# Expert blocks of 32 tokens on four column tiles in place of 64 on two, in one streaming encoder step

## The chip, the cores and the metric

The kernel runs on one core of a Trainium2 chip. Its time is what the device takes for one execution, in microseconds (us). The profile is one more execution, taken by the hardware profiler; its own span and time are given beside the timed runs.

## The reference

One inference step of a one-layer encoder for 512 prompt and 8 x 16 = 128 sample tokens, 640 in all, of width 1024, in fp32. A token mixer (differential attention and a recurrent branch) comes first, then a mixture of experts, then a norm. What matters here is the second:

```python
combine = jnp.sum(jax.nn.one_hot(e_ids, N_EXPERTS) * w_sel[..., None], axis=1)   # 2 experts a token
for e in range(N_EXPERTS):                                                       # 16 experts
    h = jax.nn.silu(xt @ lp['w1'][e]) * (xt @ lp['w3'][e])                       # 1024 -> 512, twice
    y = y + combine[:, e:e + 1] * (h @ lp['w2'][e])                              # 512 -> 1024
```

A group of four experts is chosen for each token, and two experts in the group. So 1280 rows (token, expert) are to be computed.

## The kernel before

The mixer takes the span up to about 737 us, the output projection and the routing go on up to 844. Only the routing's last part and the expert stage behind it are touched.

**Routing.** Vector operations on all tokens find each row's rank in its expert. The rows of an expert are laid into blocks of SLOT = 64; every expert has at least one block. `ovc[e]` is the number of an expert's further blocks, `ovp` a running sum of them. With thresholds (`steps`, MAXOV + 1 of them) it is counted how many blocks an expert needs and in which one a row lies. A matmul (L1453) inverts this: `idxt` holds, for each block in a column, which row pieces of the normed tokens in DRAM (`xn2_scratch`) its 128 partitions take.

**A block.** The 64 tokens of a block are gathered as 128 half rows (512 of 1024 numbers): partition 64 x + q holds half x of token q. TensorE turns them (L1726) to `xe`. The up projection (L1735) has the tokens as stationary operand, 64 columns wide, and streams the weights w1 and w3, 512 columns at a time: one half of the hidden units on column tile 0 to 63, the other on 64 to 127, for 8 pieces of the contraction, in two halves (k = 0 to 3 and 4 to 7). ScalarE takes tanh (`th`), VectorE makes `gg`, the gated hidden units. They are turned (L1743) to `hT`, and the down projection (L1754) streams w2 in the same manner. ScalarE copies the result out of PSUM to `yb` (L1785) and stores it with two DMAs (L1788) to `block_outputs`. An fp32 matmul is two MATMUL instructions in the profile.

**Order.** TensorE does in a step, for block b: up's first half, hidden units of b - 1 turned, up's second half, tokens of b + 1 turned, down of b - 1. The gather of b + 2 is issued by GpSimd (POOL, L1701) when the tokens of b + 1 are turned and VectorE has put the next column into `idx`. `xg`, `xe`, `gg`, `hT`, `yb` and each PSUM bank exist once: a copy to `yb` waits for all stores of the one before (`y_stored`), a down for the copy of the down before (`y_ready`), an up for `gg` (`gg_ready`).

**Loop.** Each engine runs the same program: for each expert a first block, then, if `ovc` is above zero, a loop over the others, with bounds loaded from `ovp` (`count`, L1646). The number of blocks is known only on the device.

**Weights.** An expert's w1 and w3 (4 MB) and w2 (2 MB) lie in one of three buffers in turn: w_0, w_1, and a third made of `late` and others. SyncE (SP) issues the loads in order: half by half, once the up projection of the expert three before has read that half (`up_done`), then w2 once its last down is done (`down_done`). A load that waits holds those behind it.

Of the kernel before, what the change touches and what calls it, by code (L numbers as in the profile page):

```python
# [14 lines left out]
P = 128  # L15
# [20 lines left out]
NSEL = 2 * TOK  # L36
SLOT = 64
MAXOV = TOK // SLOT - 1
# [14 lines left out]
K_ID, K_ONE, K_UPTO, K_SEL, K_M0, K_M1, K_RAMP, K_DOWN, K_TOK = (0, 128, 256, 384, 448, 449, 450, 578, 582)  # L53
K_STEP = K_TOK + TT
K_PIECE = K_STEP + MAXOV + 1
K_KEEP = K_PIECE + 1
NK = K_KEEP


def shape_constants():  # L60

    c = np.zeros((P, NK + TT * NE), np.float32)
# [16 lines left out]
    c[:, K_TOK:K_TOK + TT] = 2 * (p[:, None] + P * np.arange(TT))  # L79
    return c  # L80
# [945 lines left out]
def build_rest(nc, A, O, v):  # L1026
# [255 lines left out]
    idx = sb("idx", [P, 1], I32)  # L1282
    xg = sb("xg", [P, D // 2])
    sm = sb("sm", [P, TT, 16])
    xn2_pieces = xn2_d.rearrange("t (j c) -> (t j) c", j=2)
    idx_in, xg_in = sem("idx_in"), sem("xg_in")
# [54 lines left out]
    gap = sb("gap", [P, TT, NG], ctx=st4)  # L1341
    keep = sb("keep", [P, TT * NE], ctx=st4)
    oh = sb("oh", [P, 2, TT, NE], ctx=st4)
# [25 lines left out]
    with nc.Block() as block:  # L1369
        @block.sync  # L1370
        def _(sp_):
# [4 lines left out]
            sp_.dma_start(g2[:, :], A["norm2_g"].to_broadcast([P, D])).then_inc(r_in, 16)  # L1376
            sp_.dma_start(keep[:, :], A["shape_constants"][:, K_KEEP:K_KEEP + TT * NE]).then_inc(r_in, 16)
            sp_.dma_start(wr[:, :, 0:NG], A["w_group"][0].rearrange("(k p) n -> p k n", p=P)).then_inc(r_in, 16)
# [115 lines left out]
        def _(dve):  # L1494
# [62 lines left out]
            for i in range(2):  # L1557
# [6 lines left out]
            dve.wait_ge(oh_ready, 1)  # L1564
            nc.vector.tensor_tensor_scan(upto[:, :, :].rearrange("p e t -> p (e t)"), keep[:, :],
                                         both[:, :, :].rearrange("p e t -> p (e t)"), 0.0, ALU.mult, ALU.add) \
# [8 lines left out]
            dve.wait_ge(ranks_done, 1)  # L1575
            steps = cst[:, K_STEP:K_STEP + MAXOV + 1].rearrange("p (o j) -> p o j", o=1)
            tt(over[:, :, :], bank[7][:, TT * NE:(TT + 1) * NE].rearrange("p (e o) -> p e o", o=1)
# [43 lines left out]
    st5 = ExitStack()  # L1621
    UPC, DNC, HF, HD = KT, FE // P, FE // 2, D // 2
    xe = sb("xe", [P, 4, P], ctx=st5)
    th = sb("th", [P, HF], ctx=st5)
    gg = sb("gg", [P, HF], ctx=st5)
    hT = sb("hT", [P, 2, P], ctx=st5)
    yb = sb("yb", [P, HD], ctx=st5)
# [39 lines left out]
    with nc.Block() as block:  # L1667
# [52 lines left out]
        def _(pe):  # L1720
            def turn_tokens(b):
                pe.wait_ge(xg_in, b * 16 + 16)
                if not isinstance(b, int) or b > 0:
                    pe.wait_ge(xe_ready, b)
                for c in range(4):
                    mm = nc.tensor.transpose(TOKB[:, c * P:(c + 1) * P], xg[:, c * P:(c + 1) * P], ident)  # L1726
                mm.then_inc(xt_done, 1)

            def up(S, half):
                buf, n = S.up  # L1730
                pe.wait_ge(w13_in[half][buf], n * UP_ARRIVED[half][buf])
                for c in range(4):
                    k = half * 4 + c
                    for j in range(2):
                        mm = nc.tensor.matmul(UPB[j * SLOT:(j + 1) * SLOT, :],  # L1735
                                              xe[:, c, half * SLOT:(half + 1) * SLOT],
                                              up_rows(buf, k, k + 1)[:, 0, :, j * HF:(j + 1) * HF],
                                              start=(k == 0), stop=(k == KT - 1))
                mm.then_inc(up_done[half], 1)

            def turn_hidden():
                for c in range(2):
                    mm = nc.tensor.transpose(HIDB[:, c * P:(c + 1) * P], gg[:, c * P:(c + 1) * P], ident)  # L1743
                mm.then_inc(ht_done, 1)

            def down(S):
                buf, n = S.down
                pe.wait_ge(y_ready, S.b)
                pe.wait_ge(ht_ready, S.b)
                pe.wait_ge(w2_in[buf], n * 16)  # L1750
                for k in range(DNC):
                    j, c = k // 2, k % 2
                    for x in range(2):
                        mm = nc.tensor.matmul(DNB[x * SLOT:(x + 1) * SLOT, :], hT[:, c, j * SLOT:(j + 1) * SLOT],  # L1754
                                              w2b[buf][:, k, x * HD:(x + 1) * HD],
                                              start=(k == 0), stop=(k == DNC - 1))
                mm.then_inc(down_done, 1)
# [22 lines left out]
        def _(act):  # L1780
            def outputs(n, d):

                act.wait_ge(y_stored, n * 32 + (CREDIT - 32))
                act.wait_ge(down_done, d + CREDIT)
                nc.scalar.activation(yb[:, :], DNB[:, :], ACT.Copy).then_inc(y_ready, 1)  # L1785
                act.wait_ge(y_ready, n)
                for x in range(2):
                    act.dma_start(y_d[bass.ds((n - 1) * SLOT, SLOT), x * HD:(x + 1) * HD],  # L1788
                                  yb[x * SLOT:(x + 1) * SLOT, :]).then_inc(y_stored, 16)
# [9 lines left out]
            def last(S):  # L1799
                outputs(S.b, S.b - 1)  # L1800
                outputs(S.b + 1, S.b)
                act.wait_ge(y_stored, S.b * 32 + (CREDIT + 32))
                nc.scalar.activation(gate[:, 2:3], eps_t[:, 0:1], ACT.Copy)
# [4 lines left out]
        def _(dve):  # L1808
# [5 lines left out]
            def turned(b):  # L1814

                dve.wait_ge(xt_done, b + 1)
                nc.vector.tensor_copy(xe[:, :, :].rearrange("p c q -> p (c q)"), TOKB[:, :]).then_inc(xe_ready, 1)
                indices(b + 1)

            def hidden(S):  # L1820
                dve.wait_ge(ht_done, S.b)
                nc.vector.tensor_copy(hT[:, :, :].rearrange("p c q -> p (c q)"), HIDB[:, 0:2 * P]).then_inc(ht_ready, 1)  # L1822

            def step(S):
                if S.down is not None:
# [5 lines left out]
                dve.wait_ge(s_ready, S.b + 1)  # L1831
                nc.vector.scalar_tensor_tensor(gg[:, :], gg[:, :], 0.5, UPB[:, HF:FE], ALU.mult, ALU.mult) \
                    .then_inc(gg_ready, 1)
# [103 lines left out]
```

## Time and profile before

| | |
|---|---|
| timed runs | 1216.91 us median of 3 (1211.08 to 1217.6) |
| profiled execution | 1213.24 us, span 1211.1 us |
| TensorE busy | 1083.3 us, 89% of the span |
| granted TensorE clock | 0.956 of full, mean |
| expert stage | about 844 to 1180 us of the span |
| after it | gather of the results, last norm, output: 1180 to 1211 us |

PE is TensorE's matmuls, PEld its weight loads, DVE VectorE, ACT ScalarE, POOL GpSimd, SP SyncE; a q behind an engine's name is its sequencer, which also issues DMAs. A time line row has start, duration, engine, line of the kernel, operation, output and inputs, shape and count; in brackets the idle time before it and what ended it. PEclk 1.00 is 2.4 GHz, 0.50 is 1.2 GHz.

### The profile page before, as it was taken

Reading aid. Unit: us, or ns where it says so; the run is one execution under the profiler, and the core shown is the slowest. Engines: PE = TensorE matmul, PEld = TensorE weight load, DVE = VectorE, ACT = ScalarE, POOL = GpSimd, SP = SyncE. Lnnn points to the kernel's source line nnn. Section 1 sums busy time; section 2 is a strip of 40 time slices with the busy share of each in tenths; the row PEclk is TensorE's granted clock in tenths of the full one; section 3 lists DMA queues with packets and bytes.
Section 4 is the critical chain, followed back from the end, with each engine's and each line's share of the span. In section 5 each row is a group of like instructions: output and inputs, shape, how many; then the busy total and the mean of one; then the engine's idle time right before and its main releaser. Section 6 shows DMA issues by size and latency. Waiting matters only on the chain. (4 is left out here: it accounts for less than half of the span.)

```text
span 1211.1 us, 19620 instructions
## 1 busy us (share of the span) xinstructions
PE 1083.3 (89%) x6868; PEld 781.5 (65%) x6869; DVE 496.7 (41%) x985; ACT 266.5 (22%) x580; POOL 424.4 (35%) x461
## 2 busy tenths in 40 slices
PE   2699999999999997799979999995999999999770
PEld 2589889888888885799979995553333333333220
DVE  5327686867778687700052210225111111111016
ACT  3124352424324254311120000211000000000002
POOL 3763654738274520466546660000101011011003
PEclk9699999999999999899989999996999999999895
DMA  4363243334324320332262225916799484289976
GB/s 155 96 169 90 71 132 94 100 101 127 106 79 114 83 68 1 113 113 69 69 235 69 70 57 178 411 75 240 285 408 412 160 310 155 70 305 412 410 276 260
DMA packets 186398, 204.23 MB, mean 169 GB/s; under 512 B 13592, under 2 KB 132376, under 8 KB 186344
## 3 DMA queue, kind: packets, MB, share of 16 engines
q1 hardware_dynamic: 176728, 178.32, 43.9%
q0 software_dynamic: 3760, 12.85, 3.0%
q10 hardware_dynamic: 5856, 12.32, 3.0%
q8 instruction: 36, 0.59, 0.2%
q14 instruction: 18, 0.15, 0.0%
HBM read 180.32 MB, written 22.95 MB: 168 GB/s over the span
## 5 line engine op out<-in xcount | busy, mean ns | idle before, releaser
L179 POOL TENSOR_TENSOR wh<-raw,zcol 128x256 fp32r<-128x256 f32 x160 | 113.0, 707 | 187.5 <-DMA raw<-in_w_in 167.4
L1735 PE MATMUL bank<-w,xe 128*64 128x512 f32 x576 | 135.4, 614 | 8.6 <-DMA w<-in_w 5.9
L182 POOL TENSOR_TENSOR wl<-raw,wh 128x256 fp32r<-128x256 f32 x160 | 129.9, 812 | 12.5
L605 PE MATMUL bank<-xh,wh 128*128 128x320 f32 x384 | 121.9, 318 | 0.0
L607 PE MATMUL bank<-xh,wl 128*128 128x320 f32 x384 | 118.9, 310 | 0.0
L606 PE MATMUL bank<-xl,wh 128*128 128x320 f32 x384 | 118.8, 309 | 0.0
L1707 POOL TENSOR_TENSOR gate<-gate 128x1 f32<-128x1 f32 x27 | 5.2, 193 | 282.3 <-DVE idx L1811 280.1
L1735 PEld LDWEIGHTS bank<-w,xe 128*64 128x64 f32 x576 | 40.6, 141 | 87.9 <-issue 78.5
L605 PE MATMUL bank<-wh,xh 128*128 128x256 f32 x320 | 94.8, 296 | 0.0
L1138 POOL TENSOR_TENSOR w3h<-wraw,zcol 128x1024 fp32r<-128x1024 f32 x32 | 60.9, 1903 | 88.5 <-PE bank L1181 84.7
L606 PE MATMUL bank<-wl,xh 128*128 128x256 f32 x320 | 91.2, 285 | 0.0
L607 PE MATMUL bank<-wh,xl 128*128 128x256 f32 x320 | 91.1, 285 | 0.0
L1179 PE MATMUL bank<-bh,w3h 128*128 128x320 f32 x256 | 80.3, 314 | 6.1 <-DVE bl L1261 6.1
L1142 POOL TENSOR_TENSOR w3l<-wraw,w3h 128x1024 fp32r<-128x1024 f32 x32 | 80.9, 2529 | 2.5
L1181 PE MATMUL bank<-bh,w3l 128*128 128x320 f32 x256 | 80.0, 313 | 0.0
L1180 PE MATMUL bank<-bl,w3h 128*128 128x320 f32 x256 | 80.0, 312 | 0.0
L1822 DVE COPY hT<-bank 128x256 f32<-128x256 f32 x27 | 11.5, 425 | 165.9 <-PE bank L1743 165.9
L1179 PE MATMUL bank<-xh,w3h 128*128 128x320 f32 x256 | 79.2, 309 | 0.3 <-POOL w3l L1142 0.3
L1181 PE MATMUL bank<-xh,w3l 128*128 128x320 f32 x256 | 79.0, 309 | 0.0
L1180 PE MATMUL bank<-xl,w3h 128*128 128x320 f32 x256 | 79.0, 309 | 0.0
L605 PEld LDWEIGHTS bank<-xh,wh 128*128 128x128 f32 x384 | 72.1, 188 | 10.3 <-issue 10.3
L606 PEld LDWEIGHTS bank<-xl,wh 128*128 128x128 f32 x384 | 72.2, 188 | 0.0
(273 smaller groups left out, 2081.7 us busy)
## 6 DMA issues: line engine op xcount, KB each, us to landing
w<-in_w SPq DMA_DIRECT2D x44, 1024.0 KB, 14.9
w<-in_w SPq DMA_DIRECT2D x11, 2048.0 KB, 17.1
raw<-in_w_in SPq DMA_DIRECT2D x40, 512.0 KB, 4.8
late<-in_w SPq DMA_DIRECT2D x10, 1024.0 KB, 11.2
on<-in_w SPq DMA_DIRECT2D x5, 2048.0 KB, 15.1
kc<-in_cache_k SPq DMA_DIRECT2D x8, 1024.0 KB, 6.9
vc<-in_cache_v SPq DMA_DIRECT2D x8, 1024.0 KB, 6.3
wraw<-in_w_in SPq DMA_DIRECT2D x16, 512.0 KB, 3.8
```

The costliest lines, as they stand in the source:

```text
L179: nc.gpsimd.tensor_tensor(wh[:, k, j, :], r[:, k, :], zcol[:, 0:1].rearrange("p (a b) -> p a b", a=1) .to_broadcast([P, KT // PIECES, P]), ...
L182: ins = nc.gpsimd.tensor_tensor(wl[:, k, j, :], r[:, k, :], wh[:, k, j, :].bitcast(F32), ALU.subtract)
L605: nc.tensor.matmul(out, ah, bh, start=(k == 0), stop=False)
L606: nc.tensor.matmul(out, ah, bl, start=False, stop=False)
L607: mm = nc.tensor.matmul(out, al, bh, start=False, stop=(k == len(pairs) - 1))
L1138: nc.gpsimd.tensor_tensor(w3h[j][:, :, :], wraw[j][:, :, :], zcol3[:, 0:1].rearrange("p (a b) -> p a b", a=1).to_broadcast([P, KT, P]), AL ...
L1142: nc.gpsimd.tensor_tensor(w3l[j][:, :, :], wraw[j][:, :, :], w3h[j][:, :, :].bitcast(F32), ALU.subtract).then_inc(w3_split, 1)
L1179: nc.tensor.matmul(out, w3h[j][:, k, :], mh[:, k, c], start=(k == 0), stop=False)
L1180: nc.tensor.matmul(out, w3h[j][:, k, :], ml[:, k, c], start=False, stop=False)
L1181: mm = nc.tensor.matmul(out, w3l[j][:, k, :], mh[:, k, c], start=False, stop=(k == KT - 1))
L1735: mm = nc.tensor.matmul(UPB[j * SLOT:(j + 1) * SLOT, :], xe[:, c, half * SLOT:(half + 1) * SLOT], up_rows(buf, k, k + 1)[:, 0, :, j * HF:( ...
L1822: nc.vector.tensor_copy(hT[:, :, :].rearrange("p c q -> p (c q)"), HIDB[:, 0:2 * P]).then_inc(ht_ready, 1)
```

## The change

SLOT becomes 32, and NP = 128 / SLOT = 4 is the number of column tiles and of pieces of a row. A block has 32 tokens, gathered as 128 quarter rows. The up projection puts a quarter of the hidden units on each of four 32-column tiles and streams 256 columns to each; down likewise. Two transposes turn the tokens (four before), one the hidden units (two before). The elementwise tiles are half as wide. The result is stored with four DMAs of 32 x 256 numbers (two of 64 x 512 before). There are 20 thresholds in place of 10, and up to 55 blocks in place of 35; the thresholds are loaded later, in one tile with `keep`.

```diff
-SLOT = 64
+SLOT = 32
+NP = P // SLOT
...
-    xg = sb("xg", [P, D // 2])
+    xg = sb("xg", [P, D // NP])
...
-    xn2_pieces = xn2_d.rearrange("t (j c) -> (t j) c", j=2)
+    xn2_pieces = xn2_d.rearrange("t (j c) -> (t j) c", j=NP)
...
-    keep = sb("keep", [P, TT * NE], ctx=st4)
+    late_k = sb("late_k", [P, NK4 - NK], ctx=st4)
+    keep = late_k[:, 0:TT * NE]
...
-    UPC, DNC, HF, HD = KT, FE // P, FE // 2, D // 2
-    xe = sb("xe", [P, 4, P], ctx=st5)
+    DNC, HF, HD, XC = FE // P, FE // NP, D // NP, KT // NP
+    xe = sb("xe", [P, XC, P], ctx=st5)
...
-                for c in range(4):
+                for c in range(XC):
                     mm = nc.tensor.transpose(TOKB[:, c * P:(c + 1) * P], xg[:, c * P:(c + 1) * P], ident)
...
-                for c in range(4):
-                    k = half * 4 + c
-                    for j in range(2):
-                        mm = nc.tensor.matmul(UPB[j * SLOT:(j + 1) * SLOT, :],
-                                              xe[:, c, half * SLOT:(half + 1) * SLOT],
+                for k in range(half * KT // 2, (half + 1) * KT // 2):
+                    x, c = k // XC, k % XC
+                    for j in range(NP):
+                        mm = nc.tensor.matmul(UPB[j * SLOT:(j + 1) * SLOT, 0:2 * HF],
+                                              xe[:, c, x * SLOT:(x + 1) * SLOT],
                                               up_rows(buf, k, k + 1)[:, 0, :, j * HF:(j + 1) * HF],
                                               start=(k == 0), stop=(k == KT - 1))
...
-                for c in range(2):
-                    mm = nc.tensor.transpose(HIDB[:, c * P:(c + 1) * P], gg[:, c * P:(c + 1) * P], ident)
-                mm.then_inc(ht_done, 1)
+                nc.tensor.transpose(HIDB[:, 0:P], gg[:, :], ident).then_inc(ht_done, 1)
...
-                    for x in range(2):
-                        mm = nc.tensor.matmul(DNB[x * SLOT:(x + 1) * SLOT, :], hT[:, c, j * SLOT:(j + 1) * SLOT],
+                    for x in range(NP):
+                        mm = nc.tensor.matmul(DNB[x * SLOT:(x + 1) * SLOT, 0:HD], hT[:, k * SLOT:(k + 1) * SLOT],
...
-                act.wait_ge(y_stored, n * 32 + (CREDIT - 32))
+                act.wait_ge(y_stored, n * 16 * NP + (CREDIT - 16 * NP))
...
-                for x in range(2):
+                for x in range(NP):
                     act.dma_start(y_d[bass.ds((n - 1) * SLOT, SLOT), x * HD:(x + 1) * HD],
                                   yb[x * SLOT:(x + 1) * SLOT, :]).then_inc(y_stored, 16)
```

On TensorE, one step in the loop over an expert's further blocks (the first load of the three counts is just ahead of it). Before:

```order
L1735 MATMUL bank<-w_1,xe 64x512 x8
L1743 MATMUL bank<-cst,gg 128x128 x2
L1735 MATMUL bank<-w_1,xe 64x512 x8
L1722 ISA
L1726 MATMUL bank<-cst,xg 128x128 x4
L1754 MATMUL bank<-w_1,hT 64x512 x8
```

and after, the same place, with twice the matmuls of half the columns, and fewer transposes:

```order
L1738 MATMUL bank<-w_1,xe 32x256 x16
L1745 MATMUL bank<-cst,gg 128x128
L1738 MATMUL bank<-w_1,xe 32x256 x16
L1725 ISA
L1729 MATMUL bank<-cst,xg 128x128 x2
L1754 MATMUL bank<-w_1,hT 32x256 x16
```

No instruction has changed its place in the step; the counts and the shapes have. On ScalarE, what stands between the copy out of PSUM and the next block's tanh, before:

```order
L1785 ACTIVATE yb<-bank 128x512
L1788 ISA
L1788 DMA block_outputs<-yb 64x512
L1788 ISA
L1788 DMA block_outputs<-yb 64x512
L1794 REGISTER_ALU
L1797 ACTIVATE th<-bank 128x256
```

and after:

```order
L1785 ACTIVATE yb<-bank 128x256
L1788 ISA
L1788 DMA block_outputs<-yb 32x256
L1788 ISA
L1788 DMA block_outputs<-yb 32x256
L1788 ISA
L1788 DMA block_outputs<-yb 32x256
L1788 ISA
L1788 DMA block_outputs<-yb 32x256
L1794 REGISTER_ALU
L1797 ACTIVATE th<-bank 128x128
```

Two more stores are issued ahead of the tanh, each a quarter of the bytes.

## Rows read from the trace of the kernel before

**Rows 1.** Time line, one block inside expert 5 (start, duration, engine, line, operation)

```profile
932.34 0.66 PE L1726 MATMUL bank<-cst,xg 128*128 128x128 f32 x4
932.46 0.38 ACT L1797 ACTIVATE th<-bank 128x256 f32<-128x256 f32 x1 [6.73 <-PE bank L1735]
...
932.93 3.65 PE L1754 MATMUL bank<-on,hT 128*64 128x512 f32 x16
933.03 0.69 DVE L1817 COPY xe<-bank 128x512 f32<-128x512 f32 x1 [3.74 <-PE bank L1726]
...
934.20 0.96 POOL L1701 DMA_INDIRECT xg<-xn_scratch,idx  x1
...
936.41 3.60 PE L1735 MATMUL bank<-late,xe 128*64 128x512 f32 x16
...
936.69 0.60 ACT L1785 ACTIVATE yb<-bank 128x512 f32<-128x512 f32 x1 [3.85 <-PE bank L1754]
...
937.46 1.13 ACTq L1788 DMA_DIRECT2D block_outputs<-yb  x2
...
939.95 0.44 PE L1743 MATMUL bank<-cst,gg 128*128 128x128 f32 x2
...
940.31 3.65 PE L1735 MATMUL bank<-late,xe 128*64 128x512 f32 x16
...
943.90 0.66 PE L1726 MATMUL bank<-cst,xg 128*128 128x128 f32 x4
```

**Rows 2.** Time line of PE, behind expert 7's last up half

```profile
1059.47 0.66 PE L1726 MATMUL bank<-cst,xg 128*128 128x128 f32 x4
```

**Rows 3.** Windows: stretch, length, busy of each engine, PEclk, DMA share, GB/s

```profile
844.50:1059.40 214.90, 213.01 (x988) 71.40 (x988) 35.66 (x97) 17.64 (x36) 21.50 (x36) 0.99 0.69 254
1117.00:1168.00 51.00, 41.79 (x170) 13.53 (x170) 5.99 (x16) 3.32 (x7) 3.46 (x6) 0.90 1.04 411
1123.70:1129.00 5.30, 5.24 (x16) 1.46 (x16) 0.00 (x0) 0.00 (x0) 0.00 (x0) 0.68 1.04 406
```

**Rows 4.** Time line of PE, expert 13's first up half

```profile
1123.76 5.35 PE L1735 MATMUL bank<-w,xe 128*64 128x512 f32 x16 [2.27 <-DMA w<-in_w]
```

**Rows 5.** Time line of SP: w2 of expert 10 and of expert 15

```profile
1075.30 0.37 SPq L1323 DMA_DIRECT2D w<-in_w  x1
...
1151.28 2.38 SPq L1323 DMA_DIRECT2D w<-in_w  x1
```

**Rows 6.** DMA issues of the page: count, KB each, median us to landing

```profile
w<-in_w SPq DMA_DIRECT2D x11, 2048.0 KB, 17.1
```

**Rows 7.** Groups of the page (count, busy, mean ns, idle before)

```profile
L1822 DVE COPY hT<-bank 128x256 f32<-128x256 f32 x27 | 11.5, 425 | 165.9 <-PE bank L1743 165.9
```

**Rows 8.** Time line of PE, decode scores of the attention, 32-column tiles

```profile
448.47 1.07 PE L694 MATMUL bank<-kc,qbd 128*32 128x256 f32 x16 [0.44 <-ACT kc L790]
```

**Rows 9.** Lines L1646 and L1762, 897.4 to 902.6: TensorE's sequencer, first and last start

```profile
L1646 PEldq ALU_OP  x1: 36/36/36, 898.3 to 898.3; - x1
...
L1762 PEldq ALU_OP  x1: 36/36/36, 900.8 to 900.8; - x1
```

**Rows 10.** Time line of PE, the down at the same place

```profile
898.26 3.65 PE L1754 MATMUL bank<-w,hT 128*64 128x512 f32 x16
```

**Rows 11.** Tile xg, 1012 to 1054 (DMA idle), then 866 to 940 (weights loading)

```profile
DMA to landing us min/median/max: 3.2/3.3/3.4
...
DMA to landing us min/median/max: 5.7/6.1/7.3
```

**Rows 12.** Tile yb, the same two stretches

```profile
DMA to landing us min/median/max: 2.2/2.3/2.3
...
DMA to landing us min/median/max: 5.1/5.6/6.4
```

**Rows 13.** Time line of DVE, the compare with the thresholds

```profile
828.48 0.32 DVE L1498 TENSOR_TENSOR over<-bank,cst 128x160 f32<-128x160 f32 x1 [0.62 <-PE bank L1447]
```

**Rows 14.** Time line of ACT, the wait for the last store

```profile
1179.71 0.20 ACT L1803 ACTIVATE gate<-eps_t 128x1 f32<-128x1 f32 x1 [3.10 <-DMA block_outputs<-yb]
```

More of the change, by code:

```diff
@@ L53 @@
 K_ID, K_ONE, K_UPTO, K_SEL, K_M0, K_M1, K_RAMP, K_DOWN, K_TOK = (0, 128, 256, 384, 448, 449, 450, 578, 582)
[L54 to L57, printed above, removed]
+K_PIECE = K_TOK + TT
+NK = K_PIECE + 1
+K_KEEP = NK
+K_STEP = K_KEEP + TT * NE
+NK4 = K_STEP + MAXOV + 1
 def shape_constants():
-    c = np.zeros((P, NK + TT * NE), np.float32)
+    c = np.zeros((P, NK4), np.float32)
     p = np.arange(P)
@@ L78, in shape_constants @@
     c[:, K_DOWN:K_DOWN + 4] = 4 - np.arange(4)
-    c[:, K_TOK:K_TOK + TT] = 2 * (p[:, None] + P * np.arange(TT))
+    c[:, K_TOK:K_TOK + TT] = NP * (p[:, None] + P * np.arange(TT))
     return c
@@ L1376, in _ @@
             sp_.dma_start(g2[:, :], A["norm2_g"].to_broadcast([P, D])).then_inc(r_in, 16)
-            sp_.dma_start(keep[:, :], A["shape_constants"][:, K_KEEP:K_KEEP + TT * NE]).then_inc(r_in, 16)
+            sp_.dma_start(late_k[:, :], A["shape_constants"][:, NK:NK4]).then_inc(r_in, 16)
             sp_.dma_start(wr[:, :, 0:NG], A["w_group"][0].rearrange("(k p) n -> p k n", p=P)).then_inc(r_in, 16)
@@ L1564, in _ @@
             dve.wait_ge(oh_ready, 1)
-            nc.vector.tensor_tensor_scan(upto[:, :, :].rearrange("p e t -> p (e t)"), keep[:, :],
+            nc.vector.tensor_tensor_scan(upto[:, :, :].rearrange("p e t -> p (e t)"), keep,
                                          both[:, :, :].rearrange("p e t -> p (e t)"), 0.0, ALU.mult, ALU.add) \
@@ L1575, in _ @@
             dve.wait_ge(ranks_done, 1)
-            steps = cst[:, K_STEP:K_STEP + MAXOV + 1].rearrange("p (o j) -> p o j", o=1)
+            steps = late_k[:, K_STEP - NK:NK4 - NK].rearrange("p (o j) -> p o j", o=1)
             tt(over[:, :, :], bank[7][:, TT * NE:(TT + 1) * NE].rearrange("p (e o) -> p e o", o=1)
@@ L1621, in build_rest @@
     st5 = ExitStack()
-    UPC, DNC, HF, HD = KT, FE // P, FE // 2, D // 2
-    xe = sb("xe", [P, 4, P], ctx=st5)
+    DNC, HF, HD, XC = FE // P, FE // NP, D // NP, KT // NP
+    xe = sb("xe", [P, XC, P], ctx=st5)
     th = sb("th", [P, HF], ctx=st5)
     gg = sb("gg", [P, HF], ctx=st5)
-    hT = sb("hT", [P, 2, P], ctx=st5)
+    hT = sb("hT", [P, P], ctx=st5)
     yb = sb("yb", [P, HD], ctx=st5)
@@ L1751, in down @@
                 for k in range(DNC):
-                    j, c = k // 2, k % 2
-                    for x in range(2):
-                        mm = nc.tensor.matmul(DNB[x * SLOT:(x + 1) * SLOT, :], hT[:, c, j * SLOT:(j + 1) * SLOT],
+                    for x in range(NP):
+                        mm = nc.tensor.matmul(DNB[x * SLOT:(x + 1) * SLOT, 0:HD], hT[:, k * SLOT:(k + 1) * SLOT],
                                               w2b[buf][:, k, x * HD:(x + 1) * HD],
@@ L1781, in outputs @@
             def outputs(n, d):
-                act.wait_ge(y_stored, n * 32 + (CREDIT - 32))
+                act.wait_ge(y_stored, n * 16 * NP + (CREDIT - 16 * NP))
                 act.wait_ge(down_done, d + CREDIT)
-                nc.scalar.activation(yb[:, :], DNB[:, :], ACT.Copy).then_inc(y_ready, 1)
+                nc.scalar.activation(yb[:, :], DNB[:, 0:HD], ACT.Copy).then_inc(y_ready, 1)
                 act.wait_ge(y_ready, n)
-                for x in range(2):
+                for x in range(NP):
                     act.dma_start(y_d[bass.ds((n - 1) * SLOT, SLOT), x * HD:(x + 1) * HD],
@@ L1801, in last @@
                 outputs(S.b + 1, S.b)
-                act.wait_ge(y_stored, S.b * 32 + (CREDIT + 32))
+                act.wait_ge(y_stored, S.b * 16 * NP + (CREDIT + 16 * NP))
                 nc.scalar.activation(gate[:, 2:3], eps_t[:, 0:1], ACT.Copy)
@@ L1816, in turned @@
                 dve.wait_ge(xt_done, b + 1)
-                nc.vector.tensor_copy(xe[:, :, :].rearrange("p c q -> p (c q)"), TOKB[:, :]).then_inc(xe_ready, 1)
+                nc.vector.tensor_copy(xe[:, :, :].rearrange("p c q -> p (c q)"), TOKB[:, 0:XC * P]).then_inc(xe_ready, 1)
                 indices(b + 1)
@@ L1821, in hidden @@
                 dve.wait_ge(ht_done, S.b)
-                nc.vector.tensor_copy(hT[:, :, :].rearrange("p c q -> p (c q)"), HIDB[:, 0:2 * P]).then_inc(ht_ready, 1)
+                nc.vector.tensor_copy(hT[:, :], HIDB[:, 0:P]).then_inc(ht_ready, 1)
             def step(S):
@@ L1831, in step @@
                 dve.wait_ge(s_ready, S.b + 1)
-                nc.vector.scalar_tensor_tensor(gg[:, :], gg[:, :], 0.5, UPB[:, HF:FE], ALU.mult, ALU.mult) \
+                nc.vector.scalar_tensor_tensor(gg[:, :], gg[:, :], 0.5, UPB[:, HF:2 * HF], ALU.mult, ALU.mult) \
                     .then_inc(gg_ready, 1)
```

## Prediction

> **What bounds the kernel now.** I read the list of groups first: the expert stage's matmuls are the costliest ones, and the stage runs from 844.5 to about 1176 of a span of 1211. The reader should then see in the time line that this stage has two parts with different limits.
> Part one: up to expert 7's last block the blocks follow each other every 11.56 us, from one set of token transposes to the next (932.34 and 943.90) [rows 1], and TensorE is never idle: token transposes 0.59, down 3.48, first up half 3.54, hidden transposes 0.36, second up half 3.59. I call X the end of expert 7's last up half: 1059.4, just ahead of the transposes at 1059.47 [rows 2]. From 844.5 to X 19 blocks take 214.9 us; the DMA engines are busy 0.69 of it [rows 3], so weights are there in time.
> Part two: after X the experts have one block each, and weights arrive slower than blocks are computed. From 1117 to 1168 the DMA moves 411 GB/s at a full share [rows 3], and expert 13 waited 2.27 us for its weights [rows 4]. This part is set by when the loads can start, not by TensorE: expert 10's w2 is issued at 1075.30 (it waits for expert 7's last down), and from there the queue is never empty up to expert 15's w2, issued at 1151.28 [rows 5]; such a load lands 17.1 after its issue [rows 6], here at 1168.4.
>
> **How many blocks.** The reference's own inputs, routed by the reference, give experts 33, 33, 43, 55, 118, 271, 118, 361, 48, 42, 32, 22, 31, 25, 22, 26 rows. In blocks of 64 that is 1,1,1,1,2,5,2,6 and eight times 1, 27 in all, as the count of the hidden units' copies says [rows 7]. In blocks of 32 it is 2,2,2,2,4,9,4,12,2,2 and six times 1: 47. Ahead of X 19 blocks become 37, nearly double; behind X 8 become 10.
>
> **A block after the change.** A stream now is 16 instructions of 512 columns on two tiles, 3.42 us and a drain (3.65 in all). Per tile that is 4096 columns. The new streams have 32 instructions of 256 columns on four tiles, 2048 per tile: half, 1.71, if four tiles really run at once. The decode scores do exactly this form (32-column tiles, 128x256): 16 instructions, 1024 columns per tile, in 1.07 us with drain [rows 8]; a quarter of 3.42 is 0.86, and 0.2 drain makes 1.06. So I take full rate.
> The Trainium skill ("TensorE: Matmul & The Clock Gate", Part 3, measured speedup) reports 2.38x for three column tiles; by its 0.79 per tile the three streams would be 6.5 us and not 5.13. This trace disagrees for four tiles [rows 8], and the trace decides.
> At full rate three streams are 5.13. What lies between them is 11.56 - 3 x 3.42 = 1.30 now; four token transposes cost 0.59 and two hidden ones 0.36, so 0.115 each, and three go: 0.95. A block costs 5.13 + 0.95 = 6.08, not the 5.78 of half.
>
> **Front (to X), TensorE alone.** Last block's start: 36 x 6.08 = 218.9, its two up halves 3.9, together 222.8 against 214.9: +7.9. The first block has no down to cover the gate chain (about +1.2 relative to now): **+9**.
>
> **Front, between an expert's first and second block.** There the sequencer of TensorE loads three counts: it begins at 898.3 [rows 9] as down begins (898.26) [rows 10] and can go on to the next up at 900.8 [rows 9]: 2.65 us with the last wait, hidden now under a down of 3.48. A new down lasts 1.71. The sequencer finished issuing when down began, 32 instructions ahead of the array; a new down has 64, so it may be done only half way through (0.85 later). What sticks out is 2.65 - 1.71 = 0.95 up to 1.8. This now happens in eight experts (0 to 7) of the front, where it happened in four (4 to 7) under cover: 8 to 14, taken **+11**.
>
> **Front, under the weight loads.** Two loops have one buffer each and were far inside 11.56.
> Gather: from the token transposes to the next gather's issue 1.86 (932.34 to 934.20) [rows 1]. Two fewer transposes and a copy of 256 in place of 512 elements (a 256-element operation on ScalarE is 0.38, one of 512 is 0.60, the copy 0.69) make it about 1.4. Landing: 3.3 with idle DMA, 5.7 to 7.3 beside weight loads [rows 11]. Loop: 4.7 idle, 7.2 loaded.
> Store: copy out of PSUM to the first issue 0.77, less 0.22 (0.60 for 512, 0.38 for 256 elements); a pair of issues takes 1.14, the second starts about 0.65 behind the first, so the fourth starts 1.95 behind; landing 2.2 idle, 5.1 to 6.4 loaded [rows 12]. Loop: 0.55 + 1.95 + 2.2 = 4.7 idle, 7.8 loaded.
> Both exceed 6.08 only beside loads. Does a transfer of half or a quarter of the bytes land sooner? The extra under load is 2.4 to 2.8 for 256 KB and 2.9 to 3.4 for 128 KB, so it does not follow the bytes; I take it as it is. Were landings in proportion to bytes, the loops would stay under 6.08 and this term would be 0, which is the lower bound; the upper one goes by the longest landings.
> The Trainium skill ("DMA: Bandwidth & Descriptors", rules for kernel authors) says that under 64 KB one pays mostly overhead, which speaks against stores of 32 KB: by it four of them cost nearly four times one of 128 KB. No run here shows a transfer of that size beside loads yet.
> Load time ahead of X: experts 3 to 9 and two thirds of 10, 48 MB at some 0.38 MB/us left beside gathers and stores, 127 us, so about 16 blocks at +1.1 to 1.7; some five fall on blocks that the sequencer lengthens anyway: **+10** (0 to 19).
> What stands behind a late gather on TensorE is the down of the block before, and behind the stores on ScalarE the next tanh; both then shift the whole block.
>
> **Routing.** With 20 thresholds in place of 10 the compare on 160 elements (0.32) [rows 13] becomes 320; at 1 ns an element, two such operations and two of 90 to 190: **+0.5**. Zeroing and the constants' load change bytes that nothing waits for.
>
> **Tail (from X).** Now expert 10's w2 goes out at X + 15.9. After: token transposes, a down, two up halves, transposes and expert 7's last down, 8.3, with a loaded gather 9.4: 6.5 sooner. From there 33.6 MB of weights plus 8 x 0.52 MB of gathers and stores land in 93.1 us (1075.3 to 1168.4). After it is 10 x 0.26: 1.6 MB less, -3.9. Behind the last landing stand one up half, two downs and now two store rounds of four issues: shorter by some 2 to 3 in streams, longer by up to 3 if the array is at half clock after waits: -1. The final store lands at 1179.7 now [rows 14]. Tail: 6.5 + 3.9 + 1 = **-11.5**. What follows (gathering results, norm) is untouched.
>
> **Sum.** 0.5 + 9 + 11 + 10 - 11.5 = **+19**. The profiled execution took 1213.24 (span 1211.1): 1232. It stood 3.7 below the median of 1216.91, which would give 1236. I say **1234**.
>
> **Rivals.**
> A, above: 1234. Chance 0.60.
> B, the switches between streams overlap. If 32-column tiles let transposes and streams run into each other, a block is near 5.13. The 20 or so blocks not held by the loaded loops gain 0.95 each: -19, 1215, no change. For it: the tiles are independent. Against: now the switches cost 1.30 a block although half the tiles could run on. It decides at a period under 5.5. Chance 0.10.
> C, small transfers land beside loads as if alone: the +10 goes, 1224, on the edge. Against: the extra of 3 us for both sizes. Chance 0.13.
> D, the clock. After the 2.27 us gap the next up half took 5.35 in place of 3.60 [rows 4], and the granted clock was 0.68 of full in 1123.7 to 1129 [rows 3], a stretch partly at 1.2 GHz. The gaps of A are 1 to 2 us. If they suffice, 16 blocks have up to 1.75 us more, of which the loops absorb half: +14, 1248. Chance 0.12.
> E, four tiles give only part: at 0.79 of the rate a block is 1.36 longer, 36 of them, a fifth absorbed: +40, 1274. Against: the decode scores [rows 8]. Chance 0.05.
>
> **Range and chances.** Without the load term and with the sequencer hidden the sum is about -2, 1215; with the sequencer at 14, loads at 19 and half clock in the end it is +34, 1251. Range 1215 to 1254. A difference of 0.5% (6 us) is about what a measurement of this kernel can tell. Slower: A nearly whole, D, E and half of C, 0.82; same: B mostly and the rest of C, 0.14; faster 0.04.
>
> **What would show it.** 47 blocks; up instructions of 128x256 on 32-column tiles with 16 starting in about 0.86; block periods of 6.1 where DMA is idle (inside expert 7) and 7.2 to 7.8 beside loads, with TensorE waiting for the gather or for the copy yb; about 8 us between transposes at an expert's second block; X near 1090; TensorE mostly idle behind X, and the final store at about 1199. Wrong would be: periods above 6.5 inside expert 7 (E, or a loop that I did not see), below 5.6 (B), no waits for xg (C), a granted clock under 0.95 ahead of X (D).

## The result, and the profile after

The changed kernel takes 1232.4 us in the median of four runs (1230.2 to 1234.1), the kernel before 1215.0 in the four runs beside it (1211.1 to 1217.6): a ratio of 1.0139, with a 95% interval of 1.0111 to 1.0167. Its profiled execution took 1231.2 us with a span of 1229.0, against 1213.2 and 1211.1 before, so the two traces hold a difference of 18 us, where the medians differ by 17.

First the number of blocks and the form of the streams. The groups of the stretch from 840 to 1211 (count, busy time, mean ns, idle time before them and what ended it) are, beside [rows 7]:

```profile
L1738 PE MATMUL bank<-w,xe 128*32 128x256 f32 x2048 | 130.7, 398 | 24.9 <-DMA w<-in_w 15.2 <-issue 7.7 <-DVE gg L1832 1.6
...
L1822 DVE COPY hT<-bank 128x128 f32<-128x128 f32 x47 | 13.7, 292 | 169.9 <-PE bank L1745 169.9
```

There are 47 blocks, and the up projections are on tiles of 32 columns. Now one block inside expert 7, where the DMA engines have little to do (time line, all engines; beside [rows 1]):

```profile
1038.23 0.44 PE L1729 MATMUL bank<-cst,xg 128*128 128x128 f32 x2
...
1038.59 1.93 PE L1754 MATMUL bank<-w,hT 128*32 128x256 f32 x32
...
1039.60 0.96 POOL L1704 DMA_INDIRECT xg<-xn_scratch,idx  x1
1040.35 1.91 PE L1738 MATMUL bank<-w,xe 128*32 128x256 f32 x32
...
1041.22 1.75 ACTq L1788 DMA_DIRECT2D block_outputs<-yb  x4
1042.19 0.33 PE L1745 MATMUL bank<-cst,gg 128*128 128x128 f32 x1
1042.44 1.93 PE L1738 MATMUL bank<-w,xe 128*32 128x256 f32 x32
...
1044.31 0.44 PE L1729 MATMUL bank<-cst,xg 128*128 128x128 f32 x2
```

From one set of token transposes to the next it is 6.08 us, with no idle time: three streams of 1.71 (1.93 in the rows, with a drain of 0.2) and 0.95 between them. Half of the old 11.56 would be 5.78. The windows (stretch, length, busy time of PE, PEld, DVE, ACT and POOL, granted clock, DMA share, GB/s; beside [rows 3]) give the front, the block above, a stretch under weight loads and the tail:

```profile
840.90:1086.90 246.00, 227.06 (x3597) 119.50 (x3597) 46.88 (x186) 23.83 (x72) 42.37 (x72) 0.99 0.61 219
1038.20:1044.30 6.10, 6.10 (x103) 3.25 (x99) 1.26 (x5) 0.66 (x2) 1.16 (x2) 1.00 0.15 43
856.00:925.00 69.00, 58.48 (x904) 30.25 (x900) 11.67 (x46) 5.57 (x17) 10.41 (x18) 0.98 1.01 380
1086.90:1196.00 109.10, 77.80 (x1061) 37.73 (x1057) 13.82 (x55) 7.67 (x23) 12.92 (x23) 0.87 0.99 377
```

The front (up to X) lasts 246.0 us, against 214.9 in [rows 3]: 31 more. TensorE was idle for 1.9 of it before, and now for 19, most of it where the loads run. The time line of PE at the stage's start shows the two kinds of gap:

```profile
860.66 0.44 PE L1729 MATMUL bank<-cst,xg 128*128 128x128 f32 x2 [2.23 <-DMA xg<-xn_scratch,idx]
861.03 3.43 PE L1754 MATMUL bank<-w,hT 128*32 128x256 f32 x32
...
876.11 0.44 PE L1729 MATMUL bank<-cst,xg 128*128 128x128 f32 x2 [1.41 <-DMA xg<-xn_scratch,idx]
876.48 1.93 PE L1754 MATMUL bank<-w,hT 128*32 128x256 f32 x32
879.73 1.93 PE L1738 MATMUL bank<-late,xe 128*32 128x256 f32 x32 [1.31 <-issue]
```

One gap waits for gathered rows; it comes eight times in the front, 8.8 us together. The other waits for nothing that the profile shows ("issue"): it stands between a down and the first up half of an expert's second block, where TensorE's sequencer loads its counts, six times at 1.25 to 1.31 (experts 2 to 7). Ahead of the first block of experts 4, 5 and 7 there are three small ones of 0.21 to 0.36; the one of 0.36 waits for `gg`. Behind the gap of 2.23 the down took 3.43 in place of 1.93, the length of a stream at the lower clock level (the granted clock was 0.53 from 861.1 to 864.3).
The two tile summaries for xg, 856 to 925 (loads) and 1038 to 1076 (idle queues), beside [rows 11]:

```profile
DMA to landing us min/median/max: 4.3/5.5/6.3
...
DMA to landing us min/median/max: 2.7/2.7/2.8
```

The tail from X (the token transposes at 1086.88) to the last store's landing takes 110.7, against 120.2 from [rows 2] to [rows 14]. Its time lines of SP (w2 of expert 10), of PE at experts 13 to 15 and of ACT, beside [rows 4, 5, 14]:

```profile
1096.28 0.37 SPq L1325 DMA_DIRECT2D w<-in_w  x1
...
1146.23 3.64 PE L1738 MATMUL bank<-w,xe 128*32 128x256 f32 x32 [6.94 <-DMA w<-in_w]
1151.64 3.49 PE L1738 MATMUL bank<-w,xe 128*32 128x256 f32 x32 [1.36 <-DMA w<-in_w]
1162.71 3.64 PE L1738 MATMUL bank<-late,xe 128*32 128x256 f32 x32 [5.35 <-DMA late<-in_w]
1168.18 3.64 PE L1738 MATMUL bank<-late,xe 128*32 128x256 f32 x32 [1.42 <-DMA late<-in_w]
1179.02 3.46 PE L1738 MATMUL bank<-w,xe 128*32 128x256 f32 x32 [4.91 <-DMA w<-in_w]
...
1194.64 1.77 ACTq L1788 DMA_DIRECT2D block_outputs<-yb  x4
1197.58 0.20 ACT L1803 ACTIVATE gate<-eps_t 128x1 f32<-128x1 f32 x1 [3.11 <-DMA block_outputs<-yb]
```

TensorE waits 5 to 7 us for the weights of each of these three experts and then runs the stream at half the clock. It needs half the time for a block in a stretch where it is not the limit.

### The profile page after: what moved, and what is told of

Its sections match the earlier page's. It is cut to its first block and busy times, and to the rows that moved or that the text cites. A ratio compares the mean times of both kernels' runs of the same rounds, so it can differ in the third digit from the quotient of the medians.

```text
span 1229.0 us, 27286 instructions
## 1 busy us (share of the span) xinstructions
PE 1065.4 (87%) x10061; PEld 828.9 (67%) x10062; DVE 506.0 (41%) x1085; ACT 270.4 (22%) x620; POOL 447.9 (36%) x501
## 5 line engine op out<-in xcount | busy, mean ns | idle before, releaser
L1738 PE MATMUL bank<-w,xe 128*32 128x256 f32 x2048 | 130.7, 398 | 24.9 <-DMA w<-in_w 15.2
L1738 PEld LDWEIGHTS bank<-w,xe 128*32 128x32 f32 x2048 | 65.1, 114 | 75.3 <-issue 22.5
L1710 POOL TENSOR_TENSOR gate<-gate 128x1 f32<-128x1 f32 x47 | 9.2, 195 | 283.1 <-DVE idx L1811 281.3
L1822 DVE COPY hT<-bank 128x128 f32<-128x128 f32 x47 | 13.7, 292 | 169.9 <-PE bank L1745 169.9
L607 PEld LDWEIGHTS bank<-xh,wh 128*128 128x128 f32 x384 | 72.1, 188 | 10.3 <-issue 10.3
L609 PEld LDWEIGHTS bank<-xh,wl 128*128 128x128 f32 x384 | 72.2, 188 | 0.0
```

What stands on the lines that cost most here:

```text
L607: nc.tensor.matmul(out, ah, bh, start=(k == 0), stop=False)
L609: mm = nc.tensor.matmul(out, al, bh, start=False, stop=(k == len(pairs) - 1))
L1738: mm = nc.tensor.matmul(UPB[j * SLOT:(j + 1) * SLOT, 0:2 * HF], xe[:, c, x * SLOT:(x + 1) * SLOT], up_rows(buf, k, k + 1)[:, 0, :, j * HF: ...
L1822: nc.vector.tensor_copy(hT[:, :], HIDB[:, 0:P]).then_inc(ht_ready, 1)
```

## The experiments

The theory: the change is slower because the front's 37 blocks cost TensorE 6.08 and not 5.78, because the sequencer's count loads come out from under a down of 1.71, and because two loops of single buffers (gather, store) take longer than 6.08 beside weight loads; and what the front loses the tail can't give back, since the tail waits for weights. The rival: the loads don't matter, and the narrow form itself costs everywhere. X is below always the token transposes behind expert 7's last up half.

**Light loads, in both kernels.** From expert 3 on a quarter of each expert's weights is loaded; the matmuls stay as they are.

```diff
+            if part:
+                k1 = k0 + 1
...
-                    load13(sp_, e, buf, half)
+                    load13(sp_, e, buf, half, True)
...
-                load2(sp_, e, buf)
+                load2(sp_, e, buf, True)
```

> The changed kernel, but from expert 3 on each load brings only a quarter of its bytes (one of four contraction pieces of w1, w3 and w2; the rest of a buffer keeps an older expert's weights), so the results differ. It takes away the DMA as a limit and leaves the order of everything else. Theory (the loss of the change is made beside weight loads and its gain is capped behind expert 7 by them): the front from the first up to expert 7's last falls from 246.0 to about 235, made of 224 of TensorE and some 10 of the count loads; gathers land in 2.7 and nobody waits for xg; behind expert 7 some 74 us in place of 110.7. Total about 1184. Rival (the loss is blocks that cost more than half on TensorE, and loads play no part in the front): the front stays at 244 to 246, total about 1195.

> The kernel before with the same quarter loads (results differ in the same way). Theory: its front stays at 214.9, since nothing there waited for DMA; behind expert 7 no waits for weights, 105 in place of 120.3. Total about 1200, so without the weight loads the change would be a gain of some 15 us (1184 against 1200). Rival (the change costs TensorE time as such): the two light kernels stand as the full ones do, the changed one slower by 10 or more.

Measured: 1190.3 us for the changed kernel (ratio to the kernel before 0.9802, 0.9781 to 0.9823) and 1201.9 for the one before (0.9895, 0.9876 to 0.9915). So with the loads light the change makes the kernel 11.6 us faster, where with all of the loads it makes it 17 slower. The two light traces show where. The front is still 21.4 longer after the change (236.4 from 840.87 to 1077.26, against 215.0 from 846.27 to 1061.23): there 37 blocks stand for 19. The tail is 26.7 shorter (78.3 to 1155.60, against 105.1 to 1166.31), where 10 blocks stand for 8. With all loads these two were 31.0 and 9.5, so the loads cost the change 9.6 in the front and 17.2 in the tail. So of the light pair's difference the stage makes 5.3; another 5.4 lie ahead of it, since it begins that much earlier in the changed kernel's trace. The rival is out for the tail; in the front the larger part of the loss needs no loads.

In the light changed kernel one wait for gathered rows is left in the front (0.44); the gaps of the count loads stay, up to where X was (time line of PE):

```profile
1077.63 1.93 PE L1758 MATMUL bank<-w,hT 128*32 128x256 f32 x32
1079.44 1.93 PE L1742 MATMUL bank<-late,xe 128*32 128x256 f32 x32
...
1083.80 1.93 PE L1758 MATMUL bank<-w,hT 128*32 128x256 f32 x32
1086.99 1.93 PE L1742 MATMUL bank<-late,xe 128*32 128x256 f32 x32 [1.26 <-issue]
```

From the down's start to the next up's it is 1.81 ahead of the expert's first block and 3.19 ahead of its second: the count loads cost about 1.4, not the 1.26 that the row calls idle.
From the first up half to expert 8's (1079.44) it is 238.6 here; with all loads it is 248.2 (840.89 to 1089.06), again 9.6 more, where the prediction had 10.

**Counts loaded ahead.** TensorE loads an expert's number of further blocks and their end inside the block, while the array has a stream queued.

```diff
-            n = count(ovc, e, MAXOV)
...
+            S.early = [lambda: got.update(n=count(ovc, e, MAXOV)), lambda: got.update(hi=count(ovp, e + 1, OVMAX))]
+            step(S)
...
+                S.load_ahead()
```

> The changed kernel, with an expert's counts loaded ahead: on TensorE one load behind the issue of the first up half, one behind that of the second, and the first count is used again, so that nothing is loaded between an expert's first and second block. Theory: the idle of 1.25 to 1.31 us ahead of the second block (6 times in the front, 8.5 us with smaller ones) goes. But where weights load, the gather is next: those blocks last 7.55 to 7.65 and the gather loop with its landing of 5.5 is 6.9, so some 0.7 is left of each. Front 246 to about 240, behind expert 7 nothing. Total 5 us less, 1227. Rival (the sequencer's loads are the whole of it and independent of the gather): 10 us less. Rival 2 (the loads, now behind the up halves, hold up the transposes that follow): no change or slower.

> The changed kernel with a quarter of each expert's weights loaded from expert 3 on (three quarters of these bytes are left out, so the outputs of those experts are not the reference's), and the counts loaded ahead. In the light kernel without that edit TensorE still sits idle 1.24 to 1.30 us ahead of the first up projection of seven second blocks and 0.24 to 0.27 twice, 9.3 in all, with no gather or store waited for. If that is the sequencer alone and nothing stands behind it: 1190.3 - 9.3 = 1181 us. If a second wait of the gather or store loop fills it: 1186 to 1190.

Measured: 1226.5 with all loads (1.0097, 1.0078 to 1.0115), 6 less; and 1171.7 with light ones (0.9642, 0.9608 to 0.9676), 18.6 less than the light kernel without it. The second is more than I expected: the 9.3 that I had summed are the idle times of the front alone, without the 0.1 to 0.2 of each gap that its row does not call idle. From first up half to expert 8's the light kernel falls from 238.6 to 227.4 (842.05 to 1069.46), by 11.2: 10.3 of it in seven second blocks (experts 1 to 7, 1.4 to 1.6 each), 0.5 in the first block. What follows falls from 76.2 to 69.2, since its single-block experts load counts too. With all loads only 6.6 of the 11.2 come out in the front (241.6): the two loops fill the rest. In the front TensorE's waits for gathered rows fall only from 8.8 to 7.3, and behind the first block it now waits seven times for `gg`, 4.4 together (0.36 in the changed kernel). Each of these waits stands behind a tanh that ScalarE could begin only when it had waited for the stores, copied, and issued the next four (ACT and PE of this kernel):

```profile
929.63 0.38 ACT L1794 ACTIVATE yb<-bank 128x256 f32<-128x256 f32 x1 [4.50 <-DMA block_outputs<-yb]
...
932.12 0.28 ACT L1806 ACTIVATE th<-bank 128x128 f32<-128x128 f32 x1 [2.11 <-issue]
...
933.28 1.93 PE L1745 MATMUL bank<-late,xe 128*32 128x256 f32 x32 [0.98 <-DVE gg L1841]
```

So beside the gather loop the store loop shows, once the counts are out of the way.

**Indices first.** The copy xe is moved behind the index computation on VectorE, so that GpSimd can issue the next gather sooner; alone, and with the counts ahead.

```diff
-                nc.vector.tensor_copy(xe[:, :, :].rearrange("p c q -> p (c q)"), TOKB[:, 0:XC * P]).then_inc(xe_ready, 1)
...
+                nc.vector.tensor_copy(xe[:, :, :].rearrange("p c q -> p (c q)"), TOKB[:, 0:XC * P]).then_inc(xe_ready, 1)
```

> The changed kernel, with VectorE writing the next gather's indices ahead of the copy of the turned tokens and not behind it. The gather is issued some 0.35 us sooner, the copy ends 0.1 later. Theory: where the gather loop sets the period (8 waits of 0.45 to 2.2 us in the front), each block is 0.35 shorter, and the blocks between are set by the count loads: 3 to 4 us less in total, 1229; waits for xg on TensorE fall from 18 us to about 14. Rival (the store loop sets those periods): no change in time, and the wait moves to yb.

> Both edits that left the four stores alone: counts loaded ahead and indices made ahead of the token copy. If the two loops stand in series behind one another as the traces of the single edits read (gather first, then store), the count edit keeps its 5 to 6 us and the index edit adds 0 to 3: 1222 to 1227 us, ratio 1.006 to 1.010. If the gather alone were the limit it would add its full 10 times 0.4: about 1222. A rival, that the store loop is already the tighter one, gives 1226, the same as the counts alone, with more waiting of ScalarE for the stores and less of TensorE for gathered rows.

Measured: 1232.1 alone (1.0133, 1.0112 to 1.0155) and 1226.1 with the counts (1.0094, 1.0059 to 1.0128): nothing in either. The trace of the second says why (time line, one block under loads):

```profile
872.93 0.44 PE L1736 MATMUL bank<-cst,xg 128*128 128x128 f32 x2 [1.01 <-DMA xg<-xn_scratch,idx]
...
873.52 0.15 DVE L1820 TENSOR_SCALAR idx<-idxt 128x1 int32 x1 [3.14 <-PE bank L1736]
873.59 0.41 DVE L1827 COPY xe<-bank 128x256 f32<-128x256 f32 x1
873.76 0.19 POOL L1717 TENSOR_TENSOR gate<-gate 128x1 f32<-128x1 f32 x1 [5.72 <-DVE idx L1820]
...
874.24 0.96 POOL L1711 DMA_INDIRECT xg<-xn_scratch,idx  x1 [0.28 <-issue]
...
880.10 0.44 PE L1736 MATMUL bank<-cst,xg 128*128 128x128 f32 x2 [1.01 <-DMA xg<-xn_scratch,idx]
```

The gather starts 1.31 behind the transposes, against 1.38 with the old order (873.26 and 874.64 in the kernel with the counts alone): 0.07 won, not the 0.35 to 0.4 that I expected. The index is there 0.23 sooner, but GpSimd sits 0.28 ahead of the gather and begins it only after VectorE's copy is over. Whether the copy holds it was not tested. The row also shows the loop closed: 7.17 from transposes to transposes, 1.31 to the issue and 5.9 to the rows' arrival.

**One store in place of four**, 128 rows of 1 KB; alone, with both edits above, and with light loads.

```diff
-                for x in range(NP):
-                    act.dma_start(y_d[bass.ds((n - 1) * SLOT, SLOT), x * HD:(x + 1) * HD],
-                                  yb[x * SLOT:(x + 1) * SLOT, :]).then_inc(y_stored, 16)
+                act.dma_start(y_d[bass.ds((n - 1) * SLOT, SLOT), :].rearrange("q (x c) -> x q c", c=HD),
+                              yb[:, :]).then_inc(y_stored, 16)
```

> The changed kernel with the four stores of a block's result as one DMA of 128 rows of 1 KB. ScalarE issues one in place of four (1.77 us for four), so its store loop is some 1.3 us shorter, if the landing stays. Theory (the gather loop and the count loads set the loaded blocks; the store loop stands just behind them and TensorE hardly waits for it): nothing in the front; behind the last down two store rounds are 1.3 shorter each. Total 2 to 3 us less, 1229. Rival (the store loop sets the loaded blocks, as the prediction's 7.8 against 7.2 has it): 4 to 6 more in the front, 1224.

> Counts ahead, indices first and the single store together in the changed kernel. With the counts ahead alone TensorE waited for gg behind a late tanh, and ScalarE for stores; with the indices first alone the time did not move and the wait for stores and tanh came in its place. Theory (three loops lie within 1 us of each other, and only together do they give their worth): front 5 to 8 us shorter than with the counts alone, with the tail's 2 to 3: 1218 to 1220, about the kernel before. Rival (the gather alone is what is left): 1224.

> The changed kernel with the light loads (three quarters of the weight bytes from expert 3 on left out, outputs of those experts not the reference's) and one store of 128 rows of 1 KB in place of four. If the 26 us that one store cost come from its landing beside the weight loads (8.6 to 10.8 us there, 3.3 on idle queues), the light kernel does not feel it: 1188 to 1192 us, as with four. If the single store is slow by itself or holds ScalarE longer, it costs here too: 1200 or more.

Measured: 1259.1 alone (1.0354, 1.0334 to 1.0375), 1260.4 with both (1.0382, 1.0354 to 1.041), 1192.7 with light loads (0.9803, 0.9764 to 0.9842; 1190.3 with four stores). The first two expectations failed by 30 and 40 us, the third held. The time line of the kernel with one store, ACT and then PE, under loads:

```profile
895.85 0.39 ACT L1785 ACTIVATE yb<-bank 128x256 f32<-128x256 f32 x1 [8.44 <-DMA block_outputs<-yb]
896.42 1.05 ACTq L1787 DMA_DIRECT2D block_outputs<-yb  x1
...
904.79 0.38 ACT L1785 ACTIVATE yb<-bank 128x256 f32<-128x256 f32 x1 [6.87 <-DMA block_outputs<-yb]
...
916.45 3.38 PE L1754 MATMUL bank<-w,hT 128*32 128x256 f32 x32 [3.45 <-ACT yb L1785]
```

In the profiles 16.3 us of the loss lie in the front (262.3) and 11.2 in the tail (121.9). Between 856 and 926 the next copy starts 8.4 to 10.8 us behind the issue (8.4 in these rows), and on idle queues 3.3 (1052.25 behind 1048.94); the four stores of the changed kernel take 6.0 to 7.9 from their first issue in the same stretch. The store loop thus grows to 9 and more, and now TensorE waits for yb, up to 3.5 at a time, 19.3 in all, which it never did in the changed kernel. The page's line of ScalarE's queue tells how the transfer was made: of the changed kernel, and of this one.

```profile
q10 hardware_dynamic: 10624, 11.42, 2.8%
```

```profile
q10 hardware_dynamic: 7744, 11.40, 2.6%
```

The bytes are nearly the same and the packets 2880 fewer, 60 for each of 48 rounds of stores (47 blocks, and one round ahead of the first down). The Trainium skill ("DMA: Bandwidth & Descriptors", Why a DMA increments its semaphore by 16 and not by 1) says that the number of DMA engines is the largest one up to 16 that divides the outermost dimensions of both sides, and that each of them closes with a write to the semaphore. That gives 4 engines for this store and 16 for each of the four before, and 4 closing packets in place of 64: the trace agrees, by the 60. So each of four engines would have 32 rows to bring through between weight packets, where 16 engines had 8. That this is what makes the store slow beside loads is argued from the packets and from the light kernel, which doesn't feel the edit; one store of 128 rows on 16 engines was not run. I had counted the issues that the edit saves and not the engines that it gives up.

**w2 issued by GpSimd**, in both kernels: SP's queue then holds only w1 and w3, and w2 never waits behind them. The edit moves the w2 loads of the first three experts as well, and two of these now go out at the start of the out projection (738.87) and not behind its own loads (755.84).

```diff
-                sp_.wait_ge(down_done, b + CREDIT)
-                load2(sp_, e, buf)
...
+            def refill2(S, e):
+                pool.wait_ge(held2, e)
+                pool.wait_ge(down_done, S.b + CREDIT)
+                nc.gpsimd.tensor_tensor(gate2[:, 1:2], gate2[:, 0:1], gate2[:, 0:1], ALU.add).then_inc(held2, 1)
+                load2(pool, e + (NBUF - 1), S.down[0])
```

> The kernel before with all w2 loads issued by GpSimd in place of SyncE, behind its first gather of the expert after; SyncE only issues w1 and w3 and waits for no down. Theory (what lies behind expert 7 is set by when the weight queue can run, and it stood empty from about 1070 to 1075, with SyncE waiting for expert 7's last down): expert 11's first half is issued at about 1067 and not 1076.6, the tail is 6 to 8 us shorter, 1207 to 1209. Rival (the tail's DMA is not what sets it, or GpSimd's queue is slower): no change or slower.

> The same move in the changed kernel. Theory: there experts 8 and 9 have two blocks, so expert 11's halves wait for the second block of expert 8 (issued at 1099.63, right behind expert 10's w2 at 1096.28) and not for a w2 ahead of them; nothing is won: 1230 to 1233. That the two kernels then stand 2% apart would say that half of the tail's gain of the change was only the queue's early restart. Rival (w2 blocks there too): 5 or more less.

Measured: 1217.7 for the kernel before with it (1.0025, 1.0006 to 1.0043) and 1250.3 for the changed one (1.0281, 1.026 to 1.0302). Both expectations failed. In the kernel before, the DMA did what I wanted behind X, and it was worth 0.8 us there. Windows of 10 us, X + 100 to X + 110, of the kernel before and of this one:

```profile
1159.47:1169.47 10.00, 9.27 (x42) 2.98 (x40) 1.93 (x5) 0.38 (x1) 0.71 (x2) 0.90 0.97 392
```

```profile
1166.03:1176.03 10.00, 10.00 (x44) 3.18 (x42) 1.92 (x5) 0.38 (x1) 1.14 (x2) 0.89 0.25 98
```

The weights are all in some 7 us sooner (at 400 GB/s, by the difference of the two rates over 10 us), counted from X. But the last store's wait ends 119.4 behind X (1185.45 to 1066.03) in place of 120.2. Expert 13 waits 5.67 and not 2.27. As I read it, w2 arrives early and shares the DMA engines with the w1 and w3 that TensorE waits for, and behind the last w3 stand streams that no load shortens; no run separates the two.
The whole stage also began 6.1 later (850.63 for 844.50). 0.8 of that was there before the out projection, and the rest is one wait in it for its own weights, whose load lands 18.3 behind its issue and not 9.2 (time line of PE; the kernel before has no wait there):

```profile
757.54 16.23 PE L1439 MATMUL bank<-late 128*128 128x512 f32 x32 [5.22 <-DMA late<-in_w_out]
```

So the 1217.7 hold a loss at the start that has nothing to do with the tail; what the move is worth behind X is the 0.8. In the changed kernel the same wait is 5.92 and the stage began 6.4 later. The front is 5.1 longer (251.1) and the tail 4.2 (114.9), which with the 6.4 and 0.5 behind the stage makes the 16.2 between the two spans. TensorE's waits for gathered rows doubled, from 10.9 to 21.9: the gather goes out on GpSimd's queue behind w2 (landing 6.4 in the median, 8.2 at most, for 5.5 and 6.3).

## Why the prediction was right

**Number of blocks, rate of four tiles.** 47 blocks, and 6.08 for one inside expert 7, to the last digit. The decode scores [rows 8] were the right row to go by: a stream of 32 instructions on four tiles of 32 columns took 1.93 in its row, for 3.65 of the old one, and without the drain of some 0.2 in both that is half. A period near 5.1 (B) and one of 7.4 (E) are both out.

**TensorE alone, +9.** First block 7.24 (840.89 to 848.13), 35 periods of 6.08, two up halves of 3.9: 224.0, against 214.9.

**Counts, +11.** Shown by the light pair: 11.2. The prediction had eight experts. In the light kernel it is seven gaps (10.3) and 0.5 in the first block, where expert 0's counts fall into the wait for `gg`. In the changed kernel itself the gaps sum to 8.5 idle, near 10 with the 0.2 each that the row does not count; expert 1's count load hides under the down at half clock.

**Loops under loads, +10.** 9.6 by the light kernel against the full one. Block by block it is 8.4 of waits for gathered rows (8.8 against 0.4), 1.5 of a down at half clock less the 1.3 of the count load that hides under it, and 1.0 of smaller ones. The landing of half the bytes shrank by 0.6 on idle queues and by 0.6 beside loads [rows 11], so the extra under load, 2.8, stayed as it was, which rules out C. The gather's issue came 1.37 behind the transposes (1038.23 and 1039.60), as worked out (1.4). One part was wrong: I had the store loop at 7.8 hold TensorE as the gather does. It does take 6.6 to 8.5 (copies at 880.22, 888.38, 896.55, 905.00), and ScalarE waits 64 us for it in the stage, but under the loads its copy still ends 0.9 to 3.9 us ahead of the down that waits for it (at the tightest at 933.47, the down at 934.34). TensorE feels it once, 0.36, for `gg` behind a late tanh:

```profile
925.20 0.38 ACT L1785 ACTIVATE yb<-bank 128x256 f32<-128x256 f32 x1 [4.01 <-DMA block_outputs<-yb]
...
928.18 0.28 ACT L1797 ACTIVATE th<-bank 128x128 f32<-128x128 f32 x1 [2.59 <-issue]
...
929.34 1.93 PE L1738 MATMUL bank<-late,xe 128*32 128x256 f32 x32 [0.36 <-DVE gg L1832]
```

The gaps of the gather and of the counts let the stores catch up. With the counts ahead the same loop costs 4.4, so it stands right behind the gather loop, and is not free.

**Clock.** The front's granted clock was 0.99, as before; a single gap of 2.23 was followed by a slow stream, and gaps of 1.44 and less were not. D is out for the front.

**Tail, -11.5.** Measured -9.5. The load of expert 10's w2 went out at X + 9.4 and not X + 15.8, 6.4 sooner (predicted 6.5). From there to the last store it was 101.3 and not 104.4: 3.1 less, and predicted were 4.9. The bytes fell as worked out, but the rate too, from 411 to 398 GB/s, and streams behind waits ran at half clock.

**Routing, +0.5, and the sum.** From the counting of ranks to the matmul that inverts them the trace has 5.79 in place of 5.24 (824.09 to 829.88, 826.98 to 832.22), so the 0.5 is there. Yet the stage began 3.6 earlier. 2.9 of that the trace already had when the out projection began, and 1.3 lie between that matmul and the first up half, 0.7 of it in the first transposes and their copy, which are half as large. 31.0 - 9.5 - 3.6 is 17.9, the difference of the two spans; predicted were 30, -11.5 and 0.5, together 19. So the mechanisms were right and the closeness of the sum is in part luck: the front came out 1 too long and the tail 2 less short than worked out, and a start 4 us earlier than worked out made up for both. The out projection begins at 737.6 to 738.6 in the three traces of the kernel before and its variants, and at 734.7 to 737.1 in the ten of the changed one; what moves it was not followed.

What stays open: whether two gathers ahead (two buffers of xg) would close the gap under loads, which was not tried, and what holds the gather 0.28 behind the gate. No version of the changed kernel with all its loads beats the kernel before: the best, with the counts ahead, is 1% slower.

## What to carry to other kernels

Splitting blocks finer pays where the blocks are at most half full, so that their number hardly grows, and where their inputs are already there. With light loads this change wins 26.7 us in the tail, where 8 blocks become 10, and still loses 21.4 in the front, where 19 become 37. The whole kernel is then 12 us faster (some 5 of it in the stage, by the traces), and 30 with the counts hidden (1201.9 to 1171.7; in the light kernel before no gap of a count load shows). Where transfers set the end, the same change only makes the engine wait. Before halving a period, list every loop that has a fixed part (a landing, a sequencer's register load, a single buffer) and compare it with the new period, not with the old one, and with the queues at their busiest: 7.2 and 2.65 were hidden by 11.56 and 3.48, and not by 6.08 and 1.71. And when DMAs are merged to save issues, look at the outermost dimension of the merged one first. When a load is moved to another queue, look at which loads it now overtakes: here the out projection paid 5.2 us.

## What the hardware showed that I had not expected

- A store of 128 KB whose outermost dimension is 4 landed 3.3 us after its issue on idle queues, about as four stores of 32 KB do (2.9 from their first issue), but 8.4 to 10.8 beside weight loads, for 6.0 to 7.9 of the four.
- Four stores of 32 KB cost ScalarE's queue 1.77 us together, 0.44 each, and did not cost four landings. What the prediction cites from the Trainium skill ("DMA: Bandwidth & Descriptors", rules for kernel authors), that under 64 KB one pays mostly overhead, does not show as a cost for each of the four here: together they land sooner than the one of 128 KB, which by its packets ran on 4 engines.
- Loading counts into the sequencer of TensorE costs 1.4 to 1.6 us of the array's time ahead of an expert's second block where it is not covered; with all of the count loads moved ahead the light kernel is 18.6 us faster.
- With w2 on another queue the DMA engines moved 400 GB/s between X + 10 and X + 20 where they had moved 134, and from X on the kernel was 0.8 us faster.
